# High and low parts of the split activations in one interleaved buffer instead of two

### What does this kernel compute?

```python
def _mixer(xn, ...):
    x_a, x_b, g_a, g_b = jnp.split(xn @ w_in, ...)
    c_a, conv_state = _causal_conv(x_a, conv_prev, conv_w, conv_b)
    y_a, h_last = _rg_lru(c_a, pos, h0, w_r, b_r, w_i, b_i, lam)
    y_b, pool_state = _pool_mix(x_b, pos, pool_prev, pool_w, pool_scale)
    merged = sigmoid(g_a) * (y_a @ w_br_a) + sigmoid(g_b) * (y_b @ w_br_b)
    return merged @ w_out, ...

def _swiglu(xn, w_gu, w_down):          # 1024 -> 2 x 2816 -> 1024
    g, u = jnp.split(xn @ w_gu, [D_FF], axis=-1)
    return (silu(g) * u) @ w_down

# x = x + mixer(rmsnorm(x));  x = x + swiglu(rmsnorm(x));  out = rmsnorm(x)
```

### What was edited?

Two pairs of buffers become one buffer each, with the high and the low part of a k-tile behind each other; the names xh, xl, yh and yl become views of them. The hidden tiles' positions are taken from the flat view of the new x buffer; of the 24 in x's space, the first 12 stay where they were and the others move by 640 B. The sizes are the same in sum, and so are the instructions.

```diff
-        xh, xl = sb("xh", [P, KT, W], f32r), sb("xl", [P, KT, W], f32r)
+        xs = sb("xs", [P, KT, 2, W], f32r)
+        xh, xl = xs[:, :, 0, :], xs[:, :, 1, :]
...
-        yh, yl = sb("yh", [P, KT, PITCH], f32r), sb("yl", [P, KT, PITCH], f32r)
+        ys = sb("ys", [P, KT, 2, PITCH], f32r)
+        yh, yl = ys[:, :, 0, :], ys[:, :, 1, :]
...
             def at(q):
                 if q >= 24:
                     return dm[:, q - 24, 0:OWN]
-                flat = (xh, xl)[q // 12][:].rearrange("p k c -> p (k c)")
-                return flat[:, PITCH * (q % 12):PITCH * (q % 12) + OWN]
+                flat = xs[:].rearrange("p k s c -> p (k s c)")
+                return flat[:, PITCH * q:PITCH * q + OWN]
             return at(2 * f), at(2 * f + 1)
```

### What does the profiler show before the change?

The page is one execution under the profiler, slowest core; times in us unless marked ns, Lnnn a source line. Parts: engine busy times, 40 slices in busy tenths (PEclk is TensorE's granted clock), DMA queues, the critical chain, the costliest instruction groups (busy, mean ns, idle before and its releaser), DMA issues.

```text
span 599.8 us, 10902 instructions; the slowest of 8 cores (597.4 to 599.8 us)
## 1 busy us (share of the span) xinstructions
PE 590.1 (98%) x4020; PEld 560.4 (93%) x4020; DVE 474.2 (79%) x770; ACT 391.3 (65%) x607; POOL 75.1 (13%) x182
## 2 busy tenths in 40 slices
PE   8999999999999999999999999999999999999995
PEld 7988988989899898899999999999999999999995
DVE  5799999998998999996999989867666666644522
ACT  7579989888988887769655566646454444545410
POOL 5201012011021144400133300000000000000000
PEclk9999999999999999999999999999999999999999
DMA  8893610702602001074476578656656565645502
GB/s 220 273 306 102 152 41 31 185 0 72 150 35 71 1 1 45 28 204 148 122 221 188 181 233 246 214 160 187 185 185 194 182 179 179 187 129 173 182 1 72
DMA packets 27843, 84.95 MB, mean 142 GB/s; under 512 B 3344, under 2 KB 9104, under 8 KB 27664
## 3 DMA queue, kind: packets, MB, share of 16 engines
q1 hardware_dynamic: 26784, 82.66, 46.5%
q10 hardware_dynamic: 1008, 1.60, 0.9%
HBM read 83.10 MB, written 1.14 MB: 140 GB/s over the span
## 4 chain that ended last, share of the span: by engine, by line
PE 93%; ACT 2%; DMA 2%; DVE 1%; SPq 1%; issue 1%; DVEq 0%; ACTq 0%
PE ps L452 83%; PE ps L541 9%; DMA x<-dx 2%; PE ps L531 1%; SPq L291 0%; ACT xh L658 0%; ACT ra L715 0%; DVE ic L1001 0%; ACT ra L716 0%; ACT ra L726 0%; ACT a L721 0%; DVE xl L945 0%; DVE ic L1415 0%; DVE ring L937 0%; PE ps L521 0%
## 5 line engine op out<-in xcount | busy, mean ns | idle before, releaser
L452 PE MATMUL ps<-xh,ring 128*128 128x416 f32 (+3 forms) x1288 | 297.1, 323 | 1.1 <-DVE ic L1269 0.6
L452 PEld LDWEIGHTS ps<-xh,ring 128*128 128x128 f32 x1288 | 215.6, 188 | 7.0 <-issue 3.6
L452 PE MATMUL ps<-xl,ring 128*128 128x260 f32 (+3 forms) x716 | 201.6, 312 | 0.0
L937 DVE TENSOR_TENSOR ring<-wraw,ring 128x1024 fp32r<-128x1024 f32 x122 | 147.1, 1217 | 16.5 <-ACT ring L648 16.5
L452 PE MATMUL ps<-yh,ring 128*128 128x260 f32 x848 | 154.8, 282 | 0.0
L648 ACT ACTIVATE ring<-wraw 128x1024 fp32r<-128x1024 f32 x122 | 125.8, 1048 | 18.2 <-DMA wraw<-dw 18.2
L452 PEld LDWEIGHTS ps<-yh,ring 128*128 128x128 f32 x848 | 132.2, 189 | 0.0
L452 PEld LDWEIGHTS ps<-xl,ring 128*128 128x128 f32 x716 | 125.5, 188 | 4.5 <-issue 3.3
L452 PE MATMUL ps<-yl,ring 128*128 128x260 f32 x424 | 120.3, 284 | 0.0
L1001 DVE SCALAR_TENSOR_TENSOR ic<-tb,cst,ic 128x416 f32<-128x416 f32 (+1 forms) x120 | 77.3, 644 | 4.1 <-DVE ic L1001 0.5
L452 PEld LDWEIGHTS ps<-yl,ring 128*128 128x128 f32 x424 | 79.6, 188 | 0.0
(11 more groups left out here) (167 smaller groups left out, 611.3 us busy)
## 6 DMA issues: line engine op xcount, KB each, us to landing
wraw<-dw SPq DMA_DIRECT2D x122, 512.0 KB, 4.5
x<-dx SPq DMA_DIRECT2D x32, 208.0 KB, 4.2
wraw<-dt SPq DMA_DIRECT2D x12, 512.0 KB, 5.3
ra_odd<-dt SPq DMA_DIRECT2D x3, 512.0 KB, 11.3
x<-dx SPq DMA_DIRECT2D x6, 200.0 KB, 9.2
gw<-dgw SPq DMA_DIRECT2D x1, 1024.0 KB, 9.4
dy<-ic ACTq DMA_DIRECT2D x2, 260.0 KB, 2.7
wraw<-dw SPq DMA_DIRECT2D x2, 256.0 KB, 7.5
```

The costliest lines, as they stand in the source:

```text
L452: mm = nc.tensor.matmul(out, wt[:, c * P:(c + 1) * P], v, start=(first and q == 0), stop=(last and q == 2))
L937: V.tensor_tensor(lo, wraw[:, r % RAW, :], hi.bitcast(f32), SUB).then_inc(raw_used[r % RAW], 1)
```

### How long did it take before?

| | before |
|---|---|
| median of 3 runs | 601.42 us |
| lowest, highest | 600.86, 662.57 us |
| profiled execution | 601.63 us, slowest core's span 599.8 us |
| spans of the 8 cores | 597.4 to 599.8 us |
| TensorE matmul (PE) busy | 590.1 us, 98% |
| TensorE weight load (PEld) busy | 560.4 us, 93% |
| VectorE (DVE) busy | 474.2 us, 79% |
| ScalarE (ACT) busy | 391.3 us, 65% |
| granted TensorE clock, mean of the slowest core | 0.998 |

### What happened to the run time?

Run time stayed within half a per cent, up by 0.22%.

| | before | after |
|---|---|---|
| median of 20 runs each | 601.37 us | 602.64 us |
| ratio after / before | | 1.0022, 95% interval 1.0016 to 1.0029 |
| profiled execution, slowest core's span | 599.8 us | 600.8 us |

What follows compares the result with a forecast made beforehand. The prediction took TensorE to bound the kernel wherever the change acts and expected 0 us from the layout and the splits: 601.4 + 0 = 601.4 us. It predicted 601.3 us, range 599.4 to 603.0 us.

Steps and rivals of the forecast that it cites:

- The distance is worth nothing: High and low parts in TensorE's streams: their distance was priced at -0.2 ns a matmul, taken as nothing.
- the comparison of two stages' averages: MLP: first two products, separate buffers, 120.1 ns a matmul; down product, parts side by side, 120.3 ns; taken as equal.
- 0.6 us at most: Whole kernel: the -0.2 ns difference times roughly 3,000 matmuls whose operands move, as a bound either way.
- the forecast of no difference: Whole kernel: 601.4 + 0 = 601.4 us, with chance 0.98 of staying within 2%.
- 282 to 284 ns for a read from any buffer: TensorE's reads at 260 elements from x, y and dm: said to last alike, whatever the pitch.
- the feared collision of VectorE's low splits: Block stage: low splits colliding with TensorE's reads, costing 10% more, 40 x 65 ns = 2.6 us, giving 604.0 us.

### Why was the prediction wrong?

**The cause.** The change made the kernel 1.3 us slower (602.64 against 601.37 us) mainly because TensorE needs 121.1 ns instead of 120.0 ns for each 260-column matmul that streams the y buffer, which holds the recurrence's output and then the MLP's input: 1.12 us more in the MLP's up products (those with the gate and up weights) and 0.2 us in the branch that streams the recurrence's output. TensorE is busy without a break there, so no wait in these stages can hide the loss. With y alone put side by side the rate was 121.1 ns and cores 0 to 3 took 1.5 us more than before; with x alone the rate was 120.0 ns and they took 0.4 us more. The nearness of high and low part is not the reason: with every low part moved at least 7 places away from its high part, at the same addresses modulo 256 B, the rate stayed at 121.1 ns. What is left is the pattern of the k-tiles' and parts' start addresses, which the change altered as well.

**"The distance is worth nothing": right as said, and the wrong question.** The prediction named distance and pitch of what TensorE streams, and then priced only the distance between the parts. The runs agree that distance does nothing. But the change also doubled the k-tile's stride from 1,056 to 2,112 B (from 32 to 64 B modulo 256) and set the low part 32 B off modulo 256, and the two together cost 1.1 ns a matmul. Neither did alone: two separate buffers with the low one 32 B on ran at 120.0 ns, and two separate buffers with a 64 B step at 119.7 ns.

**The step that failed: the comparison of two stages' averages.** The prediction compared 120.1 ns in the up products (high and low in two buffers) with 120.3 ns in the down product, the MLP's last (parts side by side already), and called the difference nothing. It was the right place to look, since the hidden tiles, the down product's input, have the new step and offset: 2,112 B a tile, low part 1,056 B on. Two things went wrong. First, its window for the down product, 510 to 590 us, begins 16 us too early: the down product's first matmul starts at 526.1 us. From start to start the up products ran at 120.0 ns and the down product at 120.5 ns (63.61 us for 528 matmuls). By the prediction's own sum that is 0.5 ns times 3,000 matmuls, 1.4 us slower, in place of "0.6 us at most"; that it comes near the measured 1.3 us would have been luck, as the 1.1 ns fell on the 1,250 y matmuls. Second, the down product's average is made of several rates. Its 27 matmuls that stream the dm buffer, at the same addresses for each of the eight output tiles, as the pieces of the second, third and fourth tile in the kernel before (start, us, count):

```profile
538.41 3.40 PE L452 MATMUL ps<-dm,ring 128*128 128x260 f32 x27
546.35 3.44 PE L452 MATMUL ps<-dm,ring 128*128 128x260 f32 x27
554.31 3.40 PE L452 MATMUL ps<-dm,ring 128*128 128x260 f32 x27
```

From start to start the first output tile has 120.4 ns, and the others have 119.9 and 121.2 ns in turn. The three slower ones have the 124 and 125 ns steps of the changed up products. So the slow pattern was in the trace before the change, in three of eight output tiles.

**The range.** The time of 602.64 us lies inside 599.4 to 603.0; what missed is the direction, the forecast of no difference, where the times show +0.22% with an interval of 0.16 to 0.29%.

**Mean durations of records.** The prediction leaned on 282 to 284 ns for a read from any buffer. A record spans its neighbours' work too: after the change the y reads show

```profile
L454 PE MATMUL ps<-ys,ring 128*128 128x260 f32 x1272 | 156.1, 284 | 0.0
```

284 ns where the two y buffers had 282 and 284. A change of 1 ns in the rate cannot be read from that mean.

**What was right.** No new wait appeared. ScalarE's splits took 627 ns after 630 and VectorE's 643 ns after 645, so the feared collision of VectorE's low splits, 2.6 us in the blocks, did not happen: the blocks got 0.16 us shorter. x's layout was not free all the same: in stretches without waits the two stages of gates and pooling input took 0.20 and 0.36 us more, a net 0.4 us that the prediction put at nothing. Together with y's 1.3 us this makes 1.7 us on cores that wait for nothing; the slowest core's time rose by 1.3 us. One profiled execution of each kernel does not show where the rest went.

**What stays open.** The mechanism inside TensorE, and whether 256 B is the right modulus: both layouts at 121.1 ns also share the true stride of 2,112 B. In an unbroken run of y products the pattern of addresses goes with one rate, with exact repetition; elsewhere the addresses alone do not set it. In the down product after the change, three groups of four hidden tiles in the x buffer follow each other with the same addresses modulo 256 B, and their 12 matmuls take 1,439, 1,451 and 1,429 ns in turn (119.9, 120.9 and 119.1 ns each; to 1 ns so in every output tile but the first). What was streamed before plays a part. With y alone changed, only 3 of the 66 matmuls of a down output tile read from other addresses than before, yet the 27 that stream dm ran at 121.2 ns in the last six output tiles instead of three of them; with y side by side at a pitch of 260 they ran at 120.4 ns in all eight. How long such a memory lasts was not taken apart.

The Trainium skill, in "TensorE: Matmul & The Clock Gate", section "Wait — 56ns, not 53.3ns?", has warm back-to-back matmuls at N / 2.4 GHz + about 2.5 ns, by which 260 columns would take an estimated 110.8 ns. This stream, with a weight load for every matmul, runs at 119.7 to 121.1 ns; the measurement decides. The Trainium skill, in "SBUF — State Buffer", section "Operand start alignment", gives the element size as the legal start alignment and says that this is "about legality, not speed"; the runs here are in keeping with that: all layouts are legal, and they differ by up to 1.4 ns a matmul.

### What carries over to other kernels?

A change of layout that adds and removes no instruction can still move a kernel that TensorE bounds, by a fraction of a per cent: look at the stride between k-tiles and the offset between operands that follow each other, here modulo 256 B, and try a pitch or two. When two stages are compared for a rate, check first that each window holds its stage alone, then use start to start over whole products and look at the single steps, since a mean over a window can be made of several rates. A difference of 1 ns in 120 is invisible in mean durations and plain in the count of matmuls in a full window.

### What was unexpected of the hardware?

- The time between matmuls' starts repeats down to the nanosecond: each product of 24 takes 2,880 ns before (2,879 to 2,881) and 2,906 or 2,907 ns after, in all products of the up stage but the first four and on all eight cores.
- Two buffers with a pitch of 272 instead of 264 elements, more memory and nothing else, gave 2,873 ns, the fastest rate of all six y layouts tried; over the whole run this is 0.3 us by the medians, within the noise.
- The same 27 matmuls at the same addresses ran at 120.4 ns each and then at 119.9 and 121.2 ns in turn, within one execution; another layout of y, which 3 of the 66 matmuls around them read, changed that order.
